# The samples' state updates as four matmuls of 256 columns in two row groups, with the mask on the values

## What was changed

The mask moves from the keys to the values. `RIM` holds the masked values of four samples side by side in rows 0 to 31, those of the other four in rows 32 to 63; `KD2` is a copy of the unmasked keys in rows 32 to 63. VectorE writes the masked values in two instructions of 32 x 512 and the copy in one of 32 x 128, where it wrote `KDM` in one of 32 x 1024. TensorE multiplies the keys with the masked values of two samples at once, 256 columns, and goes to and fro between the two halves, which lie in different rows and write to different banks. A bank is announced after its second matmul. Where the blocks land and how VectorE adds them is as before.

```diff
-        KDM = tiles(25056, NB)[0:NS]
+        RIM = room[0:2 * NS, 25056:25056 + 4 * P].rearrange("p (s c) -> p s c", c=P)
+        KD2 = room[NS:2 * NS, 25568:25568 + P]
...
                 def sample_updates(h):
                     pe.wait_ge(kdm_ready, h + 1)
-                    for half in range(2):
-                        u = SU_USE + half
-                        bank = bank_free(h, u)
-                        for j in range(4):
-                            last = mm(bank[:, j * P:(j + 1) * P], KDM[:, 4 * half + j, :], RI[0:NS, NT, :], start=True, stop=True)
-                        last.then_inc(rec_ready[u % 2], 1)
+                    banks = [bank_free(h, SU_USE + half) for half in range(2)]
+                    for j in range(0, 4, 2):
+                        for half in range(2):
+                            rows = slice(NS * half, NS * half + NS)
+                            last = mm(banks[half][:, j * P:(j + 2) * P], KD2 if half else KDT[0:NS, NT, :], RIM[rows, j:j + 2, :], start=True, stop=True)
+                            if j == 2:
+                                last.then_inc(rec_ready[(SU_USE + half) % 2], 1)
...
                 def spread_keys(h):
                     dve.wait_ge(tb_ready, tb_use(h, "p7"))
-                    v.tensor_tensor(KDM, KDT[0:NS, NT:NT + 1, :].broadcast_to([NS, NB, P]),
-                                    keep["rowmask"][:, :].rearrange("p (b o) -> p b o", o=1).broadcast_to([NS, NB, P]), ALU.mult).then_inc(kdm_ready, 1)
+                    for half in range(2):
+                        mask = keep["rowmask"][:, 4 * half:4 * half + 4].rearrange("p (b o) -> p b o", o=1).broadcast_to([NS, 4, P])
+                        v.tensor_tensor(RIM[NS * half:NS * half + NS], RI[0:NS, NT:NT + 1, :].broadcast_to([NS, 4, P]), mask, ALU.mult)
+                    v.tensor_copy(KD2, KDT[0:NS, NT, :]).then_inc(kdm_ready, 1)
```

## The program it belongs to

```python
b_last = b[:, :, -1:, :]
S_new = jnp.exp(b_last[:, :, 0, :])[..., None] * S + jnp.einsum('bhsk,bhsv->bhkv', kk * jnp.exp(b_last - b), v)
```

## The kernel as it stood

| | |
|---|---|
| median of 3 runs | 1439.48 us (1436.84 to 1440.99) |
| time of the profiled execution | 1441.33 us |
| span of the profiled execution | 1439.5 us, 27690 instructions |
| TensorE matmuls (PE) busy | 1383.7 us, 96% |
| VectorE (DVE) busy | 1015.1 us, 71% |
| ScalarE (ACT) busy | 713.3 us, 50% |
| GpSimd (POOL) busy | 636.1 us, 44% |
| mean granted TensorE clock | 0.986 of full speed |

### Profiler output for the unedited kernel

One profiled execution on the slowest core, in us unless ns is written; L12 is line 12 of the kernel. 1 busy time (PEld: TensorE's weight loads), 2 busy tenths in 40 slices (PEclk: granted clock), 3 DMA queues, 4 the chain that ended last, 5 costly groups with the idle time before them and its releaser, 6 DMA issues.

```text
span 1439.5 us, 27690 instructions
## 1 busy us (share of the span) xinstructions
PE 1383.7 (96%) x10238; PEld 1309.6 (91%) x10238; DVE 1015.1 (71%) x1738; ACT 713.3 (50%) x1412; POOL 636.1 (44%) x416
## 2 busy tenths in 40 slices
PE   6999999999999998899989999999999999999998
PEld 5888999799889887669989999999999999999998
DVE  6448555855496557856598877778878777896952
ACT  6537554755564555354464444443444444444452
POOL 0000300030004002222149999999999975464840
PEclk9999999999999999999998999999999999999999
DMA  9221113110311032745411344334323448976862
GB/s 288 94 74 31 30 32 104 30 45 17 105 45 31 25 97 66 233 145 178 120 51 48 116 133 133 128 109 133 100 82 114 133 148 283 334 209 205 251 197 75
DMA packets 175126, 171.61 MB, mean 119 GB/s; under 512 B 9399, under 2 KB 145084, under 8 KB 175036
## 3 DMA queue, kind: packets, MB, share of 16 engines
q1 hardware_dynamic: 173790, 169.61, 37.4%
q10 hardware_dynamic: 1246, 0.79, 0.2%
HBM read 125.98 MB, written 44.39 MB: 118 GB/s over the span
## 4 chain that ended last, share of the span: by engine, by line
PE 47%; DVE 5%; DMA 2%; issue 1%; SPq 0%; ACT 0%; ACTq 0%; DVEq 0%
PE f_up L2389 8%; PE f_up L2391 8%; PE f_up L2390 8%; PE f_gp L2391 6%; PE f_gp L2389 6%; PE f_gp L2390 6%; DMA f_stage<-a_d 1%; PE f_dn L2389 1%; PE f_dn L2390 1%; PE f_dn L2391 1%; DMA f_ksum<-w_down 0%; DVE f_act L2991 0%; DMA a_d<-f_u 0%; DVE f_t2f L2870 0%; DVE f_t L2887 0%
## 5 line engine op out<-in xcount | busy, mean ns | idle before, releaser
L143 PE MATMUL z_ps<-h_hi,w_hi 128*128 128x352 f32 x600 | 203.0, 338 | 0.0
L145 PE MATMUL z_ps<-h_hi,w_lo 128*128 128x352 f32 x600 | 195.2, 325 | 0.0
L144 PE MATMUL z_ps<-h_lo,w_hi 128*128 128x352 f32 x600 | 194.8, 325 | 0.0
L2356 POOL TENSOR_TENSOR f_qlo<-f_raw,f_qhi 128x512 fp32r<-128x512 f32 x88 | 158.1, 1806 | 40.4 <-ACT f_qhi L2650 23.0
L2360 POOL TENSOR_TENSOR f_bring<-f_braw,f_bring 128x512 fp32r<-128x512 f32 x77 | 111.5, 1455 | 97.9 <-ACT f_bring L2681 97.7
L601 POOL TENSOR_TENSOR room<-room 128x1056 f32<-128x1056 f32 x4 | 9.7, 2436 | 311.7 <-ACT room L1269 311.7
L2356 POOL TENSOR_TENSOR f_qlo<-f_sum,f_qhi 128x512 fp32r<-128x512 f32 x66 | 120.9, 1845 | 13.0 <-ACT f_qhi L2650 13.0
L2991 DVE TENSOR_TENSOR f_act<-f_stage,f_act 128x264 fp32r<-128x264 f32 x132 | 94.7, 739 | 40.6 <-ACT f_act L2694 40.6
L143 PEld LDWEIGHTS z_ps<-h_hi,w_hi 128*128 128x128 f32 x600 | 114.7, 191 | 1.8 <-issue 1.3
L144 PEld LDWEIGHTS z_ps<-h_lo,w_hi 128*128 128x128 f32 x600 | 115.2, 192 | 0.3
L145 PEld LDWEIGHTS z_ps<-h_hi,w_lo 128*128 128x128 f32 x600 | 114.6, 191 | 0.0
(11 more groups left out here) (470 smaller groups left out, 5007.0 us busy)
## 6 DMA issues: line engine op xcount, KB each, us to landing
f_stage<-a_d SPq DMA_DIRECT2D x132, 132.0 KB, 3.1
w_raw<-w_in SPq DMA_DIRECT2D x28, 512.0 KB, 3.9
a_d<-f_u SPq DMA_DIRECT2D x11, 1056.0 KB, 9.1
f_raw<-w_gate SPq DMA_DIRECT2D x22, 512.0 KB, 5.8
f_raw<-w_up SPq DMA_DIRECT2D x22, 512.0 KB, 5.0
f_braw<-w_down SPq DMA_DIRECT2D x44, 256.0 KB, 3.8
f_ksum<-w_down SPq DMA_DIRECT2D x33, 256.0 KB, 3.2
s_d<-f_ksum SPq DMA_DIRECT2D x11, 768.0 KB
```

The costliest lines, as they stand in the source:

```text
L143: nc.tensor.matmul(out, whi[:, k, :], hi[:, k, :], start=(k == 0), stop=False)
L144: nc.tensor.matmul(out, whi[:, k, :], lo[:, k, :], start=False, stop=False)
L145: last = nc.tensor.matmul(out, wlo[:, k, :], hi[:, k, :], start=False, stop=(k == chunks - 1))
L2356: tt(qlo[i][:, :, :], source(b, i), qhi[i][:, :, :].bitcast(F32), ALU.subtract).then_inc(aw_ready, 1)
```

## Timing with the edit

The kernel needs nearly the same time, 0.24% more.

| | before | after |
|---|---|---|
| median of 20 runs each | 1441.32 us | 1443.87 us |
| lowest to highest | 1436.11 to 1443.90 us | 1440.91 to 1451.41 us |
| ratio, 95% interval | | 1.0024 (1.0013 to 1.0034) |
| span of the profiled execution | 1439.5 us | 1439.9 us |
| PE busy | 1383.7 us | 1379.2 us |

What follows compares the result with a forecast made beforehand. TensorE was taken as the bound, busy 1383.7 of 1439.5 us. Products (+2.0 to -1.5 us over four heads) and spreading (1 us, mostly vanishing) summed to about nothing: 1439.3 us, between 1436.8 and 1441.6.

Steps and rivals of the forecast that it cites:

- spreading: VectorE's masked writes, 1.50 us today: two half-size pieces and a 128-column copy take 0.2 to 0.3 us more, mostly vanishing.
- VectorE's 0.38 us: VectorE's wait for the first four products in the first head; if row groups overlap, the gain ends there.
- 0.5 us per head: First half complete after the third matmul of four, one after another: 1.5 us instead of 1.0, up to 0.5 us later.
- four heads: The change acts once per head at the recurrence's end; over four heads, between +2.0 and -1.5 us.
- slack: TensorE's 2.02 us for the sample products; VectorE's first half and eight additions set the stage's end instead.
- way to a faster end: Shorter product stage lets TensorE start everything behind it 1.1 us earlier in all four heads: 1435.0 us; faster, chance 0.09.
- price by column: Sample products on TensorE: today's price, 2.02/4, at most 0.5 us for each of the four new matmuls.
- the one in which the row groups overlap: Sample products: if saved loads count and row groups overlap, the first half comes after two steps or sooner.

## Looking back

### Why the prediction was wrong

**The outcome and its cause.** The kernel was forecast unchanged, at 1439.3 us and between 1436.8 and 1441.6; it became 0.24% slower (ratio 1.0024; medians 1443.87 us against 1441.32 us). Of the 4.6 us between forecast and measurement, 1.8 us are the base: the forecast started from the median of three executions, 1439.48 us, and that of twenty is 1441.32 us. The rest is the change and the scatter. The cause is a wait that moved along with the loop: both PSUM banks are now waited for ahead of the first product, and the second bank is free only when VectorE has copied level 7, the recurrence's last step, out of it. With each half waiting for its own bank again, and mask, columns, row groups and spreading kept, the ratio was 0.9998 (0.9986 to 1.0010). That edit also put the products of a half one behind the other; with only this order changed and the joint wait kept, the ratio was 1.0032 (1.0019 to 1.0045), so the order is not the cause. With the joint wait put into the kernel before, it was 1.0061 (1.0039 to 1.0084).

**The step that failed.** The prediction took TensorE's products to start where they did before, at 207.59 us, and let VectorE's 0.38 us bound the gain and 0.5 us per head the loss. It read the order of the matmuls in the diff, but not the place of the waits: a call that returns a bank is also a wait. Before, the first half of the products ran while VectorE was still busy with level 7, from 207.59 to 208.47 us; that overlap was worth 0.97 us in each of the first three heads, and the change gave it up. The price stood in the rows: with TensorE held until 208.47, the stage slides by 0.88 us and the time of one more semaphore. Three heads are 2.9 us; the traces show 3.26 us more in this stage.

**Heads.** The prediction counted four heads. The wait appears in three; in the last head TensorE reaches the products long after level 7, and the length from the products' start to the second squares is the same before and after (622.05 - 618.58 = 3.47 us and 625.67 - 622.23 = 3.44 us).

**The price of the products.** That they are slack was right: halved from 2.02 to 1.06 us, they brought nothing, because VectorE's additions start the rest. The prediction's way to a faster end, TensorE starting everything behind them 1.1 us earlier in each head, takes its 1.1 us from no row, and the last head's 3.44 us against 3.47 us shows 0.03 us of it. Its price by column, at most 0.5 us for a matmul of 256 columns, was near, and of its two cases the one in which the row groups overlap came true. The kernel with separate waits shows both in one trace. In the second head its second half has to wait, so the two products of the first half run alone, as four records; in the last head nothing waits, and both halves run, as eight. The third line is the first half of the kernel before, four products of 128 columns:

```profile
344.91 1.12 PE L790 MATMUL S<-room 32*128 32x256 f32 x4
...
617.19 1.14 PE L790 MATMUL S<-room 32*128 32x256 f32 x8
...
346.56 1.15 PE L788 MATMUL S<-room 32*128 32x128 f32 x8
```

Behind the first record of such a group, those of a half alone start 0.22 us apart (345.23, 345.45, 345.66), that is 0.43 us for a matmul of 256 columns; those of the kernel before start 0.11 us apart, 0.22 us for a matmul of 128. So the 1.06 us for four products are two row groups at work at the same time, and not a price of 0.27 us each. But a half streams 512 columns through its own row group either way, and so it is complete hardly earlier: in the second head its last record ends 1.10 us behind the first product in the changed kernel and 1.15 us in the kernel before. The first half came neither 0.5 us later nor 0.38 us earlier, but 0.05 us earlier, counted from the first product; the loss went through the wait.

**The spreading.** The forecast was that it costs VectorE 0.2 to 0.3 us more and that most of this vanishes in its idle time. It cost a little more: the state updates behind it start 0.42 us later. That it vanishes held in the first three heads, where the idle time ahead of level 4 shrank from some 3.3 us (3.23 to 3.31) to some 2.9 us (2.85 to 2.90); in the last head a product of level 3 now waits 0.53 us for VectorE's state updates. The spreading alone in the kernel before gave a ratio of 1.0000 (0.9990 to 1.0011).

**The rest of the loss.** 2.9 of the 3.26 us are the wait. The other 0.35 us stand in the first head alone: VectorE starts its additions that much later there in every kernel with the longer spreading (idle 0.71 and 0.73 us with separate waits, 1.70 with the joint one) and in none without it (0.38 and 1.38). It does not come from the products: there the first addition starts 0.46 us behind the end of the first half's last record, and 0.11 us in the kernels without the spreading. What it is stays open.

**The clock's share.** The whole span's clock does not explain the loss: the twenty executions of the changed kernel had a mean granted clock of 0.987, forty of the kernel before in the later comparisons 0.986. But it was not the same in all kernels: 0.988 with separate waits, 0.989 with the spreading alone, 0.983 with the joint wait in the kernel before. Executions of one kernel differ with it too: of the changed kernel one took 1451.41 us at 0.980 and one 1440.91 us at 0.991. So each ratio holds a share of the clock that no run here separates. The price of the wait itself is the 0.97 us per head of the stage, read at full clock; and the changed kernel and the one with separate waits, whose clocks are nearly the same, still lie apart, at 1.0024 and 0.9998. In the profiled execution of the changed kernel the clock stayed at 1.00 in this stage; a variant that differs only in the order of its products lost it in one head of three, the first, whose stage took 6.32 us where the changed kernel took 4.97. One trace stands for each kernel.

### What to carry to other kernels

When a diff moves a loop or collects buffers ahead of it, look where the waits inside the helpers go: a wait for the second of two buffers ahead of work on the first ends an overlap that no busy share shows. Interleave two buffers only where both are free long before; otherwise keep each wait at its first use. When work on an engine is slack, halving it brings nothing, but starting it later costs whatever exceeds the slack. And a mean over instructions that may run beside each other is not the price of one: look for a place where one of them runs alone.

### What the runs showed of the hardware

- Behind a wait of under a microsecond TensorE's clock fell, and this cost more than the wait. In the kernel before with the joint wait, TensorE stood 0.96 us and worked 2.0 us on products of 32 rows; at the end of these (third head) or in the transposes behind them (first and second) the granted clock fell from 1.00 to 0.50 (2.4 to 1.2 GHz) for about 3 us. The stage took 6.1 us instead of the 3.65 us before, of which 1.0 us is the wait. In the changed kernel, which stood 0.96 us and then 0.75 to 1.10 us ahead of the squares, it stayed at 1.00 in its profiled execution; why it fell in one and not in the other is open. The Trainium skill's page "TensorE: Matmul & The Clock Gate", section "What's actually happening", says that a monitor of how busy the array has recently been gates its clock between the half and the full rate; the 0.50 and 1.00 of these windows agree.
- Two row groups worked at the same time, whether the program goes to and fro between them or takes them in turn: the eight records of both halves took 1.13 us to and fro and 1.14 us in turn, the four of one half alone 1.12 us. The Trainium skill's page "TensorEngine Tiling (Array Packing)", section "Key Properties", says that different tiles can load weights and multiply in parallel; these records agree.
- In the second head of every kernel the last record of the first half ended 1.10 to 1.15 us after the first product began (ends are the profile's model; these records start 0.72 to 0.88 us after it), whether the half is two matmuls of 256 columns or four of 128, and VectorE's first addition came 0.11 us later.
